# Sample caches moved one page at a time instead of 2 MB at once

### Which function is being tuned?

```python
# mixer A: 8 dilated-window heads over the window cache plus the new keys
ka_all = concatenate([cache_win_k_a[j], ka], axis=1)
va_all = concatenate([cache_win_v_a[j], va], axis=1)
o_a = dilated_attn_sample(qa, ka_all, va_all, win_s)
# mixer B: 4 differential heads over pages picked by a page table
k_past = cache_k_b[j, page_table].reshape(DB, past, N_HEADS_B, 2 * HEAD_DIM)
v_past = cache_v_b[j, page_table].reshape(DB, past, N_HEADS_B, 2 * HEAD_DIM)
o_b = diff_attn_sample(qb, k_past, v_past, kb, vb, lam)
hs = hs + ab_merge(o_a, o_b, g_sub, lam_init, w_out)
# outputs among others: the last positions of ka_all and va_all
```

### Which lines change?

A window cache is moved page by page: GpSimd issues the load of a page, waits until it has landed, issues its store, and goes to the next page. For the window keys, every second page waits for the unit whose weight buffer it overwrites, from unit 4 on, where before one load waited for unit 7. A page of a paged cache is requested when the page before has landed. Past scores B move from behind unit 12 to behind unit 13. The counts in the waits are adapted; the bytes moved are the same.

```diff
-        AFTER = {3: ["squares"], 5: ["spread"], 10: ["past_scoresA"], 12: ["past_scoresB"], 16: ["new_scores"], 17: ["vt0", "probs"],
+        AFTER = {3: ["squares"], 5: ["spread"], 10: ["past_scoresA"], 13: ["past_scoresB"], 16: ["new_scores"], 17: ["vt0", "probs"],
...
-            def cache_out(n, name):
-
-                pool.wait_ge(cache_loaded, n)
-                pool.dma_start(d[name], cache[:]).then_inc(cache_stored, 16)
-
-            def pages_in(name):
+            def window(name, out, before):
+                for j in range(NPAGE):
+                    if name == "win_k" and j % 2 == 0:
+                        pool.wait_ge(unit_done, 5 + j // 2)
+                    pool.dma_start(cache[:, j], d[name][:, j]).then_inc(cache_loaded, 16)
+                    pool.wait_ge(cache_loaded, 16 * (before + j + 1))
+                    pool.dma_start(d[out][:, j], cache[:, j]).then_inc(cache_stored, 16)
+
+            def pages_in(name, before):
                 rows = d[name].rearrange("a p n -> (a p) n")
                 for j in range(NPAGE):
+                    if j:
+                        pool.wait_ge(cache_loaded, 16 * (before + j))
                     pool.indirect_dma_start(cache[:, j].rearrange("p a n -> p (a n)"), None, rows,
...
-            pool.wait_ge(unit_done, 8)
-            pool.dma_start(cache[:], d["win_k"]).then_inc(cache_loaded, 16)
-            cache_out(16, "o_win_k")
+            window("win_k", "o_win_k", 0)
 
             pool.wait_ge(index_ready, 2)
-            pool.wait_ge(cache_stored, 16)
+            pool.wait_ge(cache_stored, 16 * NPAGE)
             pool.wait_ge(*aux_full("past_scoresA1"))
-            pages_in("cache_k")
+            pages_in("cache_k", NPAGE)
             pool.wait_ge(*aux_full("past_scoresB1"))
-            pool.dma_start(cache[:], d["win_v"]).then_inc(cache_loaded, 16)
-            cache_out(16 * 10, "o_win_v")
+            window("win_v", "o_win_v", 2 * NPAGE)
...
-            pool.wait_ge(cache_stored, 32)
+            pool.wait_ge(cache_stored, 16 * 2 * NPAGE)
             pool.wait_ge(*aux_full("past_valuesA"))
-            pages_in("cache_v")
+            pages_in("cache_v", 3 * NPAGE)
...
-                    pe.wait_ge(cache_loaded, 16 * (9 if mix else 1))
+                    pe.wait_ge(cache_loaded, 16 * NPAGE * (2 if mix else 1))
...
-                    pe.wait_ge(cache_loaded, 16 * (18 if mix else 10))
+                    pe.wait_ge(cache_loaded, 16 * NPAGE * (4 if mix else 3))
```

### What does the profiler show before the change?

How to read it: one execution, slowest core, us unless ns; L and a number is a source line. 1 busy time by engine, 2 the same in 40 slices (tenths; PEclk the granted TensorE clock), 3 DMA queues, 4 the chain that set the end, 5 groups by cost and what they waited for, 6 DMA issues and landing times.

```text
span 667.0 us, 10963 instructions; the slowest of 8 cores (644.7 to 667.0 us)
## 1 busy us (share of the span) xinstructions
PE 629.4 (94%) x4305; PEld 577.4 (87%) x4305; DVE 413.4 (62%) x631; ACT 314.2 (47%) x548; POOL 212.6 (32%) x204
## 2 busy tenths in 40 slices
PE   4899999999999999978977999999999999999996
PEld 3789696999978978835656999999999899999996
DVE  3835896545201111157657888888877579899773
ACT  3844100010201201145773787777755578788761
POOL 0200050000004000042650078888320258888100
PEclk9999999888888888897988999999999799999999
DMA  8844951602014110340043788889975379889901
GB/s 204 305 123 152 331 170 63 254 0 66 32 32 131 58 33 0 127 159 1 1 158 128 223 255 264 258 263 315 329 233 190 72 194 297 278 277 320 341 1 33
DMA packets 30338, 111.26 MB, mean 167 GB/s; under 512 B 4648, under 2 KB 6952, under 8 KB 29520
## 3 DMA queue, kind: packets, MB, share of 16 engines
q1 hardware_dynamic: 26288, 96.26, 45.2%
q0 software_dynamic: 2240, 13.82, 6.6%
q10 hardware_dynamic: 1760, 0.49, 0.4%
HBM read 104.57 MB, written 5.99 MB: 166 GB/s over the span
## 4 chain that ended last, share of the span: by engine, by line
PE 85%; DVE 5%; ACT 3%; POOL 2%; DMA 2%; issue 2%; SPq 1%; DVEq 0%; ACTq 0%; POOLq 0%
PE ps L1407 31%; PE ps L1472 26%; PE ps L1406 12%; PE ps L1547 3%; PE ps L1439 3%; DVE sm L1167 2%; DMA xraw<-x_all 2%; PE ps L1520 2%; POOL sm L578 2%; PE ps L1409 1%; PE ps L1672 1%; PE ps L1714 1%; PE ps L1489 1%; ACT sm L771 1%; PE ps L1738 1%
## 5 line engine op out<-in xcount | busy, mean ns | idle before, releaser
L1227 DVE TENSOR_TENSOR clo<-craw,chi 128x1024 fp32r<-128x1024 f32 (+1 forms) x130 | 176.6, 1366 | 8.7 <-ACT chi L830 8.6
L1407 PE MATMUL ps<-xm_b,chi 128*128 128x304 f32 (+1 forms) x704 | 172.8, 337 | 0.0
L830 ACT ACTIVATE chi<-craw 128x1024 fp32r<-128x1024 f32 (+1 forms) x130 | 146.6, 1130 | 27.6 <-PE ps L1407 27.6
L1406 PE MATMUL ps<-xm_b,clo 128*128 128x152 f32 (+1 forms) x616 | 146.2, 237 | 0.0
L1472 PE MATMUL ps<-xs,whi 128*128 128x344 f32 x672 | 137.0, 342 | 0.0
L1407 PEld LDWEIGHTS ps<-xm_b,chi 128*128 128x128 f32 x704 | 127.1, 190 | 0.1
L1472 PEld LDWEIGHTS ps<-xs,whi 128*128 128x128 f32 x672 | 119.7, 211 | 3.6 <-issue 3.6
L1406 PEld LDWEIGHTS ps<-xm_b,clo 128*128 128x128 f32 x616 | 118.5, 192 | 0.0
L1407 PE MATMUL ps<-hm,chi 128*128 128x304 f32 (+1 forms) x352 | 86.2, 338 | 0.0
L618 POOL TENSOR_TENSOR gate<-gate,frstd 128x152 f32<-128x152 f32 (+1 forms) x44 | 65.1, 1479 | 50.5 <-DVE gate L1297 50.2
L1406 PE MATMUL ps<-hm,clo 128*128 128x152 f32 (+1 forms) x336 | 77.9, 232 | 0.0
(11 more groups left out here) (231 smaller groups left out, 888.4 us busy)
## 6 DMA issues: line engine op xcount, KB each, us to landing
craw<-w_gu SPq DMA_DIRECT2D x88, 512.0 KB, 5.2
craw<-w_down SPq DMA_DIRECT2D x32, 704.0 KB, 7.6
wraw<-w_in SPq DMA_DIRECT2D x22, 512.0 KB, 5.5
xraw<-x_all SPq DMA_DIRECT2D x8, 516.0 KB, 14.3
craw<-w_out SPq DMA_DIRECT2D x8, 512.0 KB, 7.0
cache<-win_k POOLq DMA_DIRECT2D x1, 2048.0 KB, 11.5
o_win_k<-cache POOLq DMA_DIRECT2D x1, 2048.0 KB, 10.1
cache<-win_v POOLq DMA_DIRECT2D x1, 2048.0 KB, 8.9
```

The source lines that it names most:

```text
L830: act.activation(chi[c % HI][:, 0:n], craw[c % RAW][:, 0:n], ACT.Copy).then_inc(chunk_hi, 1)
L1227: tt(clo[c % RAW][:, 0:n], craw[c % RAW][:, 0:n], chi[c % HI][:, 0:n].bitcast(F32), ALU.subtract).then_inc(chunk_lo, 1)
L1406: mm(bank[:, n:2 * n], w[1][:, tile], xk[:, 0], start=False, stop=False)
L1407: r = mm(bank[:, 0:2 * n].rearrange("p (s n) -> p s n", s=2), w[0][:, tile], xk, start=start, stop=stop)
```

### What were the times without the change?

| what | before |
|---|---|
| time, median of 3 (lowest to highest) | 667.07 us (666.44 to 669.2) |
| profiled execution: time, span of the slowest core (core 5) | 668.81 us, 667.0 us |
| spans of the eight cores | 644.7 to 667.0 us |
| busy share PE, DVE, ACT, POOL | 94%, 62%, 47%, 32% |
| chain that ended last, share of PE | 85% |
| window keys requested, core 5 | 60.6 us |
| past scores A begin and B end, core 5 | 75.65 us, 112.55 us |
| window values requested, store of them issued, core 5 | 112.9 us, 122.1 us |
| past values A begin, paged values first requested, past values B begin, core 5 | 193.84 us, 203.2 us, 244.70 us |

### What was expected?

TensorE was taken to bound the input projection. Waits of about 5 us before past scores A and 1 us before scores B, none given back, add about 6 us: 673 us, range 656 to 680 us.

### Faster or slower?

The edit cost 0.63% of the run time.

The changed kernel takes 672.2 us in the median of 21 runs (668.99 to 691.85), the kernel before on the same chip 667.9 us. The ratio is 1.0063, with a 95% interval of 1.0035 to 1.0092: slower by 4 us. On the chip of the last three experiments the four cores of one die ran at a lower clock whatever the kernel, so their times are read from the other die.

What follows compares the result with a forecast made beforehand.

Steps and rivals of the forecast that it cites:

- TensorE bounds the stretch: Input projection: matmuls follow without a gap from unit 10 on; no cache transfer ends a TensorE wait, so spreading removes nothing.
- The wait in front of scores A: Before past scores A: all eight window-key pages must land first, 25 us left; TensorE waits 1 to 8 us, say 5.
- eight rounds of load and store: Window keys: 2.5 to 3.5 us per 256 KB load, over half a microsecond per store; together 26 to 33 us.
- A wait of 0 to 4 us, say 1, in front of past scores B: After units 11 to 13: eight paged-key requests in a row take about 34 us, the units cover 34.3 us.
- The value caches: Behind the two key caches: far more room, so they add nothing.
- None of it given back: Behind the waits: everything follows TensorE, so the whole of about +6 us stays.
- The way to the other side: Slow cores keep the others' clock: 22.2 us less 6 us of waits, about 651 us; faster by over 0.5%: chance 0.25.

Runs made afterwards that it cites:

- the last three experiments: Fourth chip: changed kernel, pages requested without waiting for one another, 675.34 us; changed kernel, window keys whole, 676.52 us; kernel before, TensorE paused, whole transfers, 698.03 us.

### Why was the prediction right, and which of its terms were not?

The main cause: window keys that move one page after the other land 17 to 21 us too late for past scores A, the job of TensorE that reads them, and TensorE waits for them on the path of every core. With the window keys alone in pages the kernel took 675.97 us where the kernel before took 655.92 us on that chip, a second one (ratio 1.0292); with them whole and all else as changed, 653.64 us (0.9974). On the chip of the comparison only 4 us of this show, because four cores of the kernel before ran at a clock of 0.81 there and the same cores of the changed one at 1.00.

The prediction of 673 us came within 1 us of the measured 672.2 us, and it had the direction and the place of the wait right. That it came so close is luck: its sum was two misses that nearly cancel. Forecast were 6 us of waits and nothing given back; the slowest cores show 24.2 us of wait and slow restart, some 18 us given back by the clock, and 2 us by which the slowest core after began this part earlier.

- TensorE bounds the stretch, and spreading the transfers takes no wait off it: right. The kernel before shows no wait of TensorE for a cache in the input projection.
- The wait in front of scores A, put at 1 to 8 us and taken as 5: right in kind, mis-sized. It measured 16.8 to 21.1 us over the eight cores. The forecast had 26 to 33 us for eight rounds of load and store (2.5 to 3.5 us a load and the 0.55 us that a store's issue takes in the kernel before make 24 to 32 us); the slowest core needed 44.8 us. Six rounds took 4.1 to 5.3 us, and two, with SyncE's loads of 512 KB and more on the way at the same time, took 9.5 and 7.8 us. With each page requested as its memory came free and all stores behind the last landing, the same pages landed in 13.4 us on a core of another chip, and no wait was left, so it is the chain of rounds that was under-priced. The Trainium skill (DMA: Bandwidth & Descriptors, section "Anatomy of one DMA — SWDGE (gpsimd) path") puts a constant of about 2 us on each transfer, most of it for completion. The trace agrees: on the slowest core of the changed kernel a store of 32 KB landed in 2.5 us and one of 512 KB in 3.2 us, so a chain of eight pays most of the time of a small transfer eight times.
- A term was left out: after the wait TensorE restarts at the lower of its two levels (a granted clock of 0.50 from 94 to 98 us on the slowest core), and scores A took 8.6 to 10.0 us instead of 7.0 on the eight cores.
- A wait of 0 to 4 us, say 1, in front of past scores B, which read the paged keys: none on any core in the profiled execution of the changed kernel. With the window keys whole and all else as changed, on a third chip, four cores waited 1.8 to 5.9 us there, so the margin was as thin as forecast. The value caches added no wait, as forecast.
- "None of it given back" failed. From the end of scores A to the end of past values B the slowest core took 170.6 us before and 155.1 us after, 15.5 us back, and 2.9 us more in the two units behind: TensorE had 1.00 of its clock there where it had 0.81 before. What kept it up is not shown.
- The way to the other side, that the slow cores might keep the clock of the others: this came about, but against 24 us of loss instead of 6, so it only brought the time back to where it had been forecast. On a third chip, where all cores of the kernel before had 1.00 from 120 to 240 us, nothing could be given back: 672.62 us against 651.52 us, ratio 1.0336 (1.0304 to 1.0367).

### What carries over to other kernels?

Transfers that wait for one another cost a round trip each; request the pieces as their memory comes free and put one wait behind all of them (13.4 us for the eight pages here, instead of 44.8). Before a chain of transfers is put in front of a job, work out its length from the landing time of one piece beside the other traffic of that stretch, not from a quiet one. And where the cores of one program differ in granted clock, compare core by core: here the slowest core moved by 3.6 us while a core whose clock had not been held down moved by 24.3 us, and only the second shows what the change costs.

### What was unexpected of the hardware?

A third value of the granted clock, 0.81, set the time of the kernel before. On one chip it held cores 0, 1, 4 and 5 from about 117 to 280 us, and 288 matmuls took 50.36 us instead of 45.65 us; on another, the same kernel ran at 1.00 there, and was 16 us quicker. The Trainium skill (TensorE: Matmul & The Clock Gate, section "Seeing it yourself") describes a limit on peak current that takes a whole die to 13/16 of the clock, 0.8125, in dense work on several cores, and holds it while the load lasts. The figure agrees with the 0.81; the extent doesn't, as two cores of each die had 0.81 and two had 1.00, and there the measurement decides. Nor did it always last: with the window keys whole and all else as changed, core 0 on the second chip had 0.81 from 70 to 80 us, 1.00 from 95 to 100 us and 0.81 from 100 to 110 us, with TensorE busy throughout. A pause is no sure cure: after 17 to 21 us of standstill with whole transfers, the clock of that chip's cores was 0.92 to 0.95 from 120 to 160 us. With no standstill and the caches behind scores A moved page by page, it was 1.00 on all eight cores there, but on the lower die of another chip it was 0.89 to 0.91 with either, so what kept the clock up stays open.
